# Two decoder layers in front of a diffusion block: the input loaded by token tile, rows normed by token tile, the second norm's turned rows by halves

## Chip, cores and metric

One core of a Trainium2 chip runs the whole program. The metric is device microseconds (us) of one launch, the median of several runs; less is better.

## The reference, cut to what matters

256 tokens of width 1024 pass through two layers (`first_block`) and then through a second block whose code is not touched. All inputs and outputs are float32. In each layer the rows are normed twice, and both norms are touched by the change:

```
def rms_norm(x, gain):
    xf = x.astype(jnp.float32)
    y = xf * lax.rsqrt(jnp.mean(xf * xf, axis=-1, keepdims=True) + NORM_EPS)
    return (y * gain.astype(jnp.float32)).astype(x.dtype)

h = x
for i in range(DEPTH):                       # DEPTH = 2
    a = rms_norm(h, attn_norm[i])            # the first norm
    proj = a @ w_in[i]
    ...                                      # three mixers
    h = h + mix @ w_out[i]
    f = rms_norm(h, ffn_norm[i])             # the second norm
    h = h + (jax.nn.silu(f @ w_ffn_gate[i]) * (f @ w_ffn_up[i])) @ w_ffn_down[i]
    h = h + jax.nn.sigmoid(h @ ple_w_gate[i]) * (p[i] @ ple_w_proj[i])
```

## The kernel before, in words

The kernel is written engine by engine: each engine has its own list of instructions in a fixed order, and engines meet only at semaphores. The 256 tokens are two tiles of 128 rows; `h3` holds them as [row, tile, feature], in SBUF for the whole program. Every large matrix product is made of three products of a high and a low float32r part (`triple`): ScalarE rounds a weight piece to its high part (`split_high`, L553, the copy on L559), VectorE subtracts it from the piece to get the low part (`split_low`, L561, L566), and TensorE waits for the low part. Weight pieces of 1 MB pass through a ring of four places; SyncE issues the load of a piece once the piece four before it has been used. Products collect in the two halves of the PSUM tensor `pg` (turns named in `GEMM`), small products and transposes in the two halves of `pm` (turns named in `M`): a turn may begin when the turn two before it, in the same half, has been read.

A norm of the rows has five steps, each on another engine:

1. ScalarE squares a tile with a running sum into one column of `ss` (`squares`, L2179). The event `e_ss` is set once, after the second tile.
2. VectorE forms mean plus epsilon for both tiles (L2905, at the layer boundary L2903), takes the reciprocal root of the two columns at once with eight dependent operations (`rsqrt`, L2834 to L2848), and scales the rows, one operation for each tile (L2909, `norm_rows`).
3. TensorE turns the scaled rows (`tr`, L2472), eight transposes of 128x128 for each tile. In the first norm a turn holds all eight of a tile (`tile_transposes`, turns `norm0_t0`, `norm0_t1`). In the second norm a turn holds four chunks of features of both tiles (`norm1_transposes`, turns `norm1a`, `norm1b`), and the loop runs over the tiles outside and over the turns inside, so that both turns are finished by the second tile.
4. ScalarE writes gain times the turned rows as high parts (L2193 for the first norm, L2202 for the second).
5. VectorE subtracts to get low parts (L2918 and L2929); the first products wait for them.

Four places in the program matter.

- The head of layer 0. SyncE issues the constants, the whole of x as one transfer (`loaded_h`), four pieces of `w_in`, and then some twenty small loads of parameters with the next pieces between them. ScalarE, VectorE and TensorE wait for `loaded_h`. ScalarE splits the first two pieces (`daq_0`, `daq_1`) before it writes high parts of rows. The projections come in the order daq, dak (96 products of 128x512), xbc0, xbc1, small, gqk, dav and so on.
- The second norm of either layer. `w_out`'s last products end with one addition for each tile into `h` (L3205); TensorE then makes the products of `plep` into the turns `pp_t0` and `pp_t1`, which ScalarE copies out (L2405). `norm1a` lies in the half of `pp_t0`, `norm1b` in the half of `pp_t1`. The first gate and up products (`gu0`) follow.
- The boundary between the layers. VectorE finishes the last quarter of `h` (L3244, L3246), tile by tile; ScalarE squares the last 256 features of each tile behind it. TensorE ends layer 0 with 24 products of 128x2 (`modulation_columns`, turn `modTb`), and VectorE reads that turn (`modulation_in`, L3033) before it starts the norm of layer 1.
- The end of layer 1, where the second block takes the sums of squares (`e_ss` again, L1631).

## Time and profile before

| | |
|---|---|
| median of 3 runs | 1866.68 us (1863.3 to 1868.4) |
| the profiled execution, its own time | 1867.29 us |
| its span in the profile | 1865.5 us |
| TensorE busy, matmuls | 1802.3 us, 97% of the span |
| VectorE, ScalarE busy | 1246.0 us (67%), 906.5 us (49%) |
| share of the chain that ended last: TensorE, VectorE, ScalarE | 84%, 6%, 3% |

The profile page gives shares over the whole span; the timeline of an engine lists its instructions in order of time, with the idle time before them and who ended it; the chain is followed back from the last instruction to what released each step. TensorE is nearly always busy, so what counts is the few places where it stands, and which engine it stands for.

### The profile page before, as it was taken

To read this page: it belongs to the slowest core of one execution; us is meant where nothing else is said; L and a number is where in the kernel's file an instruction comes from. 1 tells how busy PE (TensorE), PEld (TensorE's weight loads), DVE (VectorE), ACT (ScalarE), POOL (GpSimd) and SP (SyncE) were. 2 spreads that over 40 slices of the span, in tenths; PEclk is the share of its full clock that TensorE was granted. 3 is DMA by queue.
4 is the path that set the end of the run, shared out by engine and by line. 5 is a ranking of instruction groups with operands and counts; after the bars stand their busy time and mean duration, and the time that the engine had idled before them with its cause. 6 is when DMAs were issued, how large, how long until landed. Compare 5 with 4: busy or idle time off the path is not lost.

```text
span 1865.5 us, 30182 instructions
## 1 busy us (share of the span) xinstructions
PE 1802.3 (97%) x12082; PEld 1630.1 (87%) x12082; DVE 1246.0 (67%) x1635; ACT 906.5 (49%) x1095; POOL 25.6 (1%) x32
## 2 busy tenths in 40 slices
PE   6999999999999999999999999999999999999998
PEld 5877899988987799989989999898999977899886
DVE  5877655545788665546386766667676785576784
ACT  5665433434574533335453445445444544465772
POOL 2000000001000000000000000000000000000000
PEclk9999999998999999999999999999999999999999
DMA  8568578554558566652322221222222122352012
GB/s 196 172 203 271 147 186 198 184 178 142 182 181 271 159 181 181 192 193 82 106 75 58 75 62 57 70 68 69 60 77 58 57 91 91 108 175 74 24 51 107
DMA packets 273243, 238.40 MB, mean 128 GB/s; under 512 B 32288, under 2 KB 242240, under 8 KB 272848
## 3 DMA queue, kind: packets, MB, share of 16 engines
q1 hardware_dynamic: 271872, 233.21, 41.3%
q0 software_dynamic: 1232, 3.25, 0.7%
q8 instruction: 98, 1.61, 0.4%
q14 instruction: 41, 0.34, 0.1%
HBM read 235.39 MB, written 1.05 MB: 127 GB/s over the span
## 4 chain that ended last, share of the span: by engine, by line
PE 84%; DVE 6%; ACT 3%; DVEq 2%; issue 2%; DMA 1%; ACTq 1%; SPq 1%
PE pg L2469 34%; PE pg L1224 32%; PE pm L1224 11%; PE pm L2469 4%; PE pm L1227 2%; DMA ring<-in_w_in 1%; DVE ring_r L566 1%; PE pm L2472 1%; DVEq L1689 1%; ACT ring_r L559 1%; DVE work L1700 1%; DVE ring_r L1653 0%; DVE ring L1687 0%; SPq L2081 0%; ACT work L810 0%
## 5 line engine op out<-in xcount | busy, mean ns | idle before, releaser
L566 DVE TENSOR_TENSOR ring_r<-ring,ring_r 128x2048 fp32r<-128x2048 f32 (+1 forms) x126 | 283.6, 2261 | 160.1 <-ACT ring_r L559 154.4
L2469 PE MATMUL pg<-ring_r,work_r 128*128 128x512 f32 (+1 forms) x1776 | 382.4, 373 | 5.3 <-DVEq L2944 2.9
L1224 PE MATMUL pg<-ring_r,work_r 128*128 128x256 f32 (+3 forms) x1792 | 382.2, 324 | 2.1 <-DVE work_r L1659 1.0
L2469 PEld LDWEIGHTS pg<-ring_r,work_r 128*128 128x128 f32 x1776 | 308.0, 190 | 67.1 <-issue 7.8
L1224 PE MATMUL pg<-ring_r 128*128 128x256 f32 (+3 forms) x1008 | 328.4, 326 | 4.8 <-DVEq L783 2.2
L1224 PEld LDWEIGHTS pg<-ring_r,work_r 128*128 128x128 f32 x1792 | 301.9, 191 | 26.8 <-issue 2.8
L2469 PE MATMUL pg<-work_r,ring_r 128*128 128x256 f32 x2688 | 318.7, 281 | 6.7 <-DVE ring_r L566 3.6
L2469 PEld LDWEIGHTS pg<-work_r,ring_r 128*128 128x128 f32 x2688 | 317.3, 188 | 8.2 <-DVE ring_r L566 4.5
L559 ACT ACTIVATE ring_r<-ring 128x2048 fp32r<-128x2048 f32 (+1 forms) x126 | 237.3, 1891 | 176.3 <-DMA ring<-in_w_ffn_up 72.1
L1224 PE MATMUL pg<-work_r,ring_r 128*128 128x512 f32 (+1 forms) x976 | 264.1, 360 | 0.5 <-DVEq L1654 0.5
L1224 PEld LDWEIGHTS pg<-ring_r 128*128 128x128 f32 x1008 | 191.9, 190 | 18.9 <-DVEq L783 3.1
L1224 PEld LDWEIGHTS pg<-work_r,ring_r 128*128 128x128 f32 x976 | 173.1, 189 | 27.0 <-DVEq L1654 0.8
L775 ACT ACTIVATE ring_r<-ring 128x1024 fp32r<-128x1024 f32 x80 | 85.0, 1063 | 66.1 <-DMA ring<-in_hg_w_in 56.5
L782 DVE TENSOR_TENSOR ring_r<-ring,ring_r 128x1024 fp32r<-128x1024 f32 x80 | 97.9, 1224 | 14.3 <-issue 7.0
L1700 DVE COPY_PREDICATED work<-work,pm 128x1024 f32<-128x1024 uint8 x64 | 85.3, 1332 | 22.6 <-issue 12.8
L1687 DVE TENSOR_TENSOR work<-work 128x1024 f32<-128x1024 f32 x56 | 66.1, 1223 | 42.4 <-PE pm L1224 41.4
L1687 DVE TENSOR_TENSOR ring<-ring,work 128x1024 f32<-128x1024 f32 x56 | 66.1, 1222 | 33.1 <-PE pm L1224 24.8
L1224 PE MATMUL pg<-work_r,work_r 128*128 128x256 f32 (+1 forms) x360 | 73.8, 323 | 0.0
L911 ACT ACTIVATE work<-pg 128x1024 f32<-128x1024 f32 x32 | 32.8, 1025 | 81.8 <-PE pg L1224 81.7
L929 ACT COPY prm<-ring 128x1024 f32<-128x1024 f32 x28 | 31.8, 1136 | 78.7 <-DVEq L1689 71.4
L1224 PE MATMUL pm<-work 128*128 128x128 f32 x544 | 68.6, 275 | 0.0
L929 ACT COPY prm<-work 128x1024 f32<-128x1024 f32 x28 | 31.9, 1139 | 69.0 <-DVEq L1689 67.2
(373 smaller groups left out, 2072.3 us busy)
## 6 DMA issues: line engine op xcount, KB each, us to landing
ring<-in_hg_w_in SPq DMA_DIRECT2D x80, 512.0 KB, 3.8
ring<-in_w_in SPq DMA_DIRECT2D x36, 1024.0 KB, 5.2
ring<-in_ada_w SPq DMA_DIRECT2D x24, 1024.0 KB, 7.6
ring<-in_w_ffn_gate SPq DMA_DIRECT2D x44, 512.0 KB, 4.0
ring<-in_w_ffn_up SPq DMA_DIRECT2D x44, 512.0 KB, 5.3
ring<-in_w_ffn_down SPq DMA_DIRECT2D x22, 1024.0 KB, 4.9
ring<-in_w_out SPq DMA_DIRECT2D x12, 1024.0 KB, 6.3
ring<-in_ple_w_gate SPq DMA_DIRECT2D x8, 1024.0 KB, 4.9
```

Of the source, the lines that this page charges most:

```text
L559: W.high_done(A.activation(hi, W.raw(i, name)[:, 0:hi.shape[1]], ACT.Copy))
L566: W.low_done(V.tensor_tensor(lo, W.raw(i, name)[:, 0:lo.shape[1]], W.hi(i, name).bitcast(f32), ALU.subtract))
L775: A.activation(HS.hi(name), HW.slot(name), ACT.Copy)
L782: V.tensor_tensor(HS.lo(name), HW.slot(name), HS.hi(name).bitcast(f32), ALU.subtract)
L911: HGEMM.release(A.activation(dst, HGEMM.buf(f"{name}{b}"), func, scale=scale), f"{name}{b}")
L929: A.copy(k_level.rearrange("p (n r m) -> p n r m", r=2, m=1 << lev), halves_of(b, KF, KB, lev))
L1224: return T.matmul(out_, lhsT, rhs, start=first, stop=last)
L1227: return T.transpose(out_, in_, ident)
L1687: V.tensor_tensor(ap[:, :, :, r, :], ap[:, :, :, r, :], dec[:, :, :, 1 - r, 0].unsqueeze(3).to_broadcast([P, 2, 512 // m, m]), ALU.mult)
L1689: event.set(dve.drain())
L1700: turns.release(V.copy_predicated(maps3, bc(mask3[:, lev, :], [J, P], 1), j3(turns.buf(name))), name)
L2469: return T.matmul(out_, lhsT, rhs, start=first, stop=last)
```

## The change

- The input is loaded in two transfers, one for each tile. The first adds to the constants' semaphore (the three engines wait for 32 there), the second to `loaded_h`.
- `e_ss` is set after each tile's squares: four times a layer in place of two.
- `norm_rows` goes through mean, root and scaling for tile 0 and then for tile 1. The root is `shrunk_rsqrt` on one column: six dependent operations instead of eight; what it leaves out is a constant factor, which the scaling operation multiplies back in as a second operation.
- At the boundary `modulation_in` for the `modTb` turn moves from before the norm of layer 1 to between its two tiles.
- In the second norm the loops over tiles and turns change places: `norm1a` gets four transposes of tile 0 and four of tile 1, then `norm1b`.
- In the head, ScalarE splits only `daq_0` before the rows' high parts; `daq_1` is split behind them, ahead of `dak_0`.

```diff
-        e_ss, ... = Event("squares_summed", 2), ...
+        e_ss, ... = Event("squares_summed", 4), ...
...
-            sp.dma_start(h3, d["x"][0].rearrange("(t p) n -> p t n", p=P)).then_inc(loaded_h, 16)
+            sp.dma_start(h3[:, 0], d["x"][0, 0:P]).then_inc(loaded_const, 16)
+            sp.dma_start(h3[:, 1], d["x"][0, P:S]).then_inc(loaded_h, 16)
...
-                if t == NT - 1 and last:
+                if last:
                     e_ss.set(act.drain())
+            act.wait_ge(loaded_const, 32)
+            squares(0)
             act.wait_ge(loaded_h, 16)
-            for t in range(NT):
-                squares(t)
-            split_high(act, 0, *w_in_pieces[:2])
+            squares(1)
+            split_high(act, 0, w_in_pieces[0])
...
                 if i == 0:
-                    split_high(act, i, w_in_pieces[2])
+                    split_high(act, i, *w_in_pieces[1:3])
...
                 def norm1_transposes():
-                    for t in range(NT):
-                        e_xn.wait(pe, i, 3 + t)
-                        for a, name in enumerate(("norm1a", "norm1b")):
-                            if t == 0:
-                                M.wait_free(pe, name, i)
+                    for a, name in enumerate(("norm1a", "norm1b")):
+                        M.wait_free(pe, name, i)
+                        for t in range(NT):
+                            if a == 0:
+                                e_xn.wait(pe, i, 3 + t)
                             for c in range(4):
                                 last = tr(...)
-                            if t == NT - 1:
-                                M.done(last)
+                        M.done(last)
...
+        SHRINK = -27.0 / 1024.0
+        def shrunk_rsqrt(dve, y, x, tmp):
+            V.tensor_scalar(y.bitcast(i32), x.bitcast(i32), -0.5, float(0x5F3759DF), ALU.mult, ALU.add)
+            dve.drain()
+            V.scalar_tensor_tensor(tmp, y, x, y, ALU.mult, ALU.mult)
+            dve.drain()
+            V.scalar_tensor_tensor(tmp, tmp, -10.0 / 3.0, tmp, ALU.add, ALU.mult)
+            dve.drain()
+            V.scalar_tensor_tensor(y, tmp, 5.0, y, ALU.add, ALU.mult)
+            dve.drain()
+            V.scalar_tensor_tensor(tmp, y, x, y, ALU.mult, ALU.mult)
+            dve.drain()
+            V.scalar_tensor_tensor(y, tmp, 0.5625 / SHRINK, y, ALU.add, ALU.mult)
+            dve.drain()
...
                 def norm_rows(turn):
-                    e_ss.wait(dve, i, turn)
-                    ...
-                    rsqrt(dve, rstd, n_b[:, 0:NT], n_a[:, 0:NT])
                     for t in range(NT):
-                        e_xn.set(V.tensor_scalar(xn3[:, t, :], h3[:, t, :], rstd[:, t:t + 1], None, ALU.mult))
+                        col = slice(t, t + 1)
+                        e_ss.wait(dve, i, 2 * turn - 1 + t)
+                        ...
+                        shrunk_rsqrt(dve, rstd[:, col], n_b[:, col], n_a[:, col])
+                        e_xn.set(V.tensor_scalar(xn3[:, t, :], h3[:, t, :], rstd[:, col], SHRINK, ALU.mult, ALU.mult))
+                        if i and turn == 1 and t == 0:
+                            modulation_in(1, i - 1)
...
-                if i + 1 < DEPTH:
-                    modulation_in(1)
```

TensorE's order at the second norm, before (layer 0; each row an instruction, what it writes and reads, its shape, what it waits for; `mixer_psum_free1` frees the half of `norm1a`, `mixer_psum_free0` that of `norm1b`):

```order
629 L2469 MATMUL pm<-ring_r,work_r_25624 128x512
630 L2472 MATMUL pm<-cst,work 128x128 [waits mixer_psum_free1,rows_normed]
631 L2472 MATMUL pm<-cst,work 128x128 x3
632 L2472 MATMUL pm<-cst,work 128x128 [waits mixer_psum_free0]
633 L2472 MATMUL pm<-cst,work 128x128 x3
634 L2472 MATMUL pm<-cst,work 128x128 [waits rows_normed]
```

And with the change:

```order
629 L2470 MATMUL pm<-ring_r,work_r_25624 128x512
630 L2473 MATMUL pm<-cst,work 128x128 [waits rows_normed,mixer_psum_free1]
631 L2473 MATMUL pm<-cst,work 128x128 x3
632 L2473 MATMUL pm<-cst,work 128x128 [waits rows_normed]
633 L2473 MATMUL pm<-cst,work 128x128 x3
634 L2473 MATMUL pm<-cst,work 128x128 [waits mixer_psum_free0]
```

The wait for the second tile's rows moves ahead of the wait for `norm1b`'s half of `pm`, and `norm1a` is complete after eight transposes instead of twelve.

VectorE's order at the boundary, before (`prm<-pm,prm` is `modulation_in`):

```order
264 L3246 TENSOR_TENSOR h<-h,work 128x256
265 L3033 TENSOR_TENSOR prm<-pm,prm 128x24 [waits mixer_psum_filled]
266 L2903 SCALAR_TENSOR_TENSOR work<-work 128x2 [waits squares_summed]
267 L2834 TENSOR_SCALAR work<-work 128x2
268 L2836 TENSOR_TENSOR work<-work 128x2
```

And with the change:

```order
276 L3267 TENSOR_TENSOR h<-h,work 128x256
277 L2929 SCALAR_TENSOR_TENSOR work<-work 128x1 [waits squares_summed]
278 L2855 TENSOR_SCALAR work<-work 128x1
279 L2857 SCALAR_TENSOR_TENSOR work<-work 128x1
280 L2859 SCALAR_TENSOR_TENSOR work<-work 128x1
281 L2861 SCALAR_TENSOR_TENSOR work<-work 128x1
282 L2863 SCALAR_TENSOR_TENSOR work<-work 128x1
283 L2865 SCALAR_TENSOR_TENSOR work<-work 128x1
284 L2934 TENSOR_SCALAR work<-h,work 128x1024
285 L2920 TENSOR_TENSOR prm<-pm,prm 128x24 [waits mixer_psum_filled]
286 L2929 SCALAR_TENSOR_TENSOR work<-work 128x1 [waits squares_summed]
```

Nothing stands between the last piece of `h` and the norm of tile 0 any more; the wait for `modTb` stands behind the scaled rows of tile 0.

ScalarE's order in the head, before:

```order
2 L2179 ACTIVATE work<-h 128x1024 [waits h_loaded]
3 L2179 ACTIVATE work<-h 128x1024
4 L559 ACTIVATE ring_r<-ring 128x2048 [waits weights_ready0]
5 L559 ACTIVATE ring_r<-ring 128x2048 [waits weights_ready1]
6 L2193 ACTIVATE work_r_4096<-pm,prm 128x128 [waits mixer_psum_filled,attn_norm_loaded]
```

And with the change:

```order
2 L2180 ACTIVATE work<-h 128x1024 [waits const_loaded]
3 L2180 ACTIVATE work<-h 128x1024 [waits h_loaded]
4 L559 ACTIVATE ring_r<-ring 128x2048 [waits weights_ready0]
5 L2195 ACTIVATE work_r_4096<-pm,prm 128x128 [waits mixer_psum_filled,attn_norm_loaded]
6 L2195 ACTIVATE work_r_4096<-pm,prm 128x128 x7
```

The split of `daq_1` (`weights_ready1`) has gone from between `daq_0` and the rows' high parts to behind the sixteen of them.

## Rows read from the trace of the kernel before

**Rows 1.** The page's first part: busy time of the engines.

```profile
PE 1802.3 (97%) x12082; PEld 1630.1 (87%) x12082; DVE 1246.0 (67%) x1635; ACT 906.5 (49%) x1095; POOL 25.6 (1%) x32
```

**Rows 2.** Timeline of TensorE, layer 0: start, duration, operation, count, idle and its releaser.

```profile
18.65 24.58 PE L2469 MATMUL pg<-ring_r,work_r 128*128 128x512 f32 x96 [0.98 <-DVEq L2921]
...
70.66 5.92 PE L2469 MATMUL pg<-work_r,ring_r 128*128 128x256 f32 x48 [1.55 <-DVE ring_r L566]
...
87.42 11.42 PE L2469 MATMUL pg<-ring_r,work_r 128*128 128x512 f32 x48
```

**Rows 3.** The chain in the head, in order of time: start, length, what.

```profile
18.65 13.43 PE pg L2469 x48
32.09 0.38 SPq L2059
...
40.98 7.93 DMA ring<-in_w_in
...
48.93 1.93 ACT ring_r L559
```

**Rows 4.** Timelines of SyncE's queue and of VectorE in the head.

```profile
31.45 0.43 SPq L2081 DMA_DIRECT2D prm<-in_ssd_d  x1
...
68.31 2.29 DVE L566 TENSOR_TENSOR ring_r<-ring,ring_r 128x2048 fp32r<-128x2048 f32 x1 [0.17 <-issue]
```

**Rows 5.** Timeline of TensorE at layer 0's second norm.

```profile
219.89 0.66 PE L2472 MATMUL pm<-cst,work 128*128 128x128 f32 x4
221.10 1.53 PE L2472 MATMUL pm<-cst,work 128*128 128x128 f32 x12 [0.55 <-ACT work L2405]
224.18 5.89 PE L2469 MATMUL pg<-work_r,ring_r 128*128 128x256 f32 x48 [1.55 <-DVEq L2934]
```

**Rows 6.** Timelines of VectorE and of ScalarE at the same place.

```profile
214.42 1.22 DVE L3205 TENSOR_TENSOR h<-h,pg 128x1024 f32<-128x1024 f32 x1 [0.24 <-PE pg L2469]
216.93 0.17 DVE L2905 TENSOR_SCALAR work<-work 128x2 f32<-128x2 f32 x1 [1.29 <-ACTq L2181]
...
219.08 1.42 DVE L2909 TENSOR_SCALAR work<-h,work 128x1024 f32<-128x1024 f32 x2
...
222.23 3.66 ACT L2202 ACTIVATE work_r<-pm,prm 128x256 fp32r<-128x256 f32 x8 [1.18 <-PE pm L2472]
226.05 5.53 ACT L559 ACTIVATE ring_r<-ring 128x2048 fp32r<-128x2048 f32 x3 [0.15 <-issue]
```

**Rows 7.** Timeline of TensorE at the boundary between the layers.

```profile
436.03 2.73 PE L2469 MATMUL pm<-cst,work 128*128 128x2 f32 x24
441.84 3.68 PE L2472 MATMUL pm<-cst,work 128*128 128x128 f32 x16 [3.08 <-DVE work L2909]
446.49 24.04 PE L2469 MATMUL pg<-ring_r,work_r 128*128 128x512 f32 x96 [0.97 <-DVEq L2921]
```

**Rows 8.** Timelines of VectorE and of ScalarE at the same place.

```profile
437.18 0.43 DVE L3246 TENSOR_TENSOR h<-h,work 128x256 f32<-128x256 f32 x1
...
438.91 0.15 DVE L2903 SCALAR_TENSOR_TENSOR work<-work 128x2 f32<-128x2 f32 x1
...
441.04 1.42 DVE L2909 TENSOR_SCALAR work<-h,work 128x1024 f32<-128x1024 f32 x2
...
443.91 4.88 ACT L2193 ACTIVATE work_r<-pm,prm 128x128 fp32r<-128x128 f32 x16 [3.69 <-PE pm L2472]
```

**Rows 9.** Stretches, TensorE: from:to, length, busy (count), granted clock, DMA share, GB/s.

```profile
439.20:439.60 0.40, 0.00 (x0) 0.85 1.05 404
...
449.50:450.00 0.50, 0.50 (x3) 0.78 0.00 0
```

**Rows 10.** Stretch at the second norm: PE, PEld, DVE, ACT, POOL busy, then clock, DMA.

```profile
222.60:224.20 1.60, 0.05 (x2) 0.05 (x1) 0.95 (x3) 1.40 (x5) 0.00 (x0) 1.00 1.18 320
```

**Rows 11.** Groups by line, VectorE: a two-operation scaling; count, busy, mean ns, idle.

```profile
L1663 DVE TENSOR_SCALAR work<-work 128x1024 f32<-128x1024 f32 x8 | 5.6, 694 | 6.3 <-ACTq L912 5.5 <-issue 0.7
```

More of the change, by code:

```diff
@@ L1630, in second_dve @@
             low = lambda n, b, *names: hg_low(dve, n, b, *names)
-            e_ss.wait(dve, DEPTH, 1)
+            e_ss.wait(dve, DEPTH, 2)
             V.tensor_tensor(st_a[:, NT:2 * NT], ss[:, 0:2], ss[:, 2:4], ALU.add)
@@ L2464, in _ @@
         def _(pe):
-            pe.wait_ge(loaded_const, 16)
-            pe.wait_ge(loaded_h, 16)
+            pe.wait_ge(loaded_const, 32)
             for i in range(DEPTH):
@@ L2891, in rope_tables @@
                 V.tensor_scalar(cosr, ang, lim, -lim, ALU.min, ALU.max).then_inc(sin_in, 1)
-            dve.wait_ge(loaded_const, 16)
-            dve.wait_ge(loaded_h, 16)
+            dve.wait_ge(loaded_const, 32)
             for i in range(DEPTH):
@@ L2898, in release, with modulation_in @@
                     M.release(ins, name)
-                def norm_rows(turn):
-                    e_ss.wait(dve, i, turn)
-                    if i and turn == 1:
-                        V.scalar_tensor_tensor(n_b[:, 0:NT], ss[:, 2:4], 1.0 / D, n_c[:, 0:NT], ALU.mult, ALU.add)
-                    else:
-                        V.tensor_scalar(n_b[:, 0:NT], ss[:, 0:2], 1.0 / D, EPS, ALU.mult, ALU.add)
-                    dve.drain()
-                    rsqrt(dve, rstd, n_b[:, 0:NT], n_a[:, 0:NT])
-                    for t in range(NT):
-                        e_xn.set(V.tensor_scalar(xn3[:, t, :], h3[:, t, :], rstd[:, t:t + 1], None, ALU.mult))
+                def modulation_in(k, layer):
+                    name, half = ("modTa", "modTb")[k], slice(12 * k, 12 * k + 12)
+                    M.wait_filled(dve, name, layer)
+                    src = M.buf(name)[:, 0:24].rearrange("p (c s) -> p c s", s=2)
+                    M.release(V.tensor_tensor(mods4[:, layer, half, :], src, mods4[:, layer, half, :], ALU.add), name)
+                def norm_rows(turn):
+                    for t in range(NT):
+                        col = slice(t, t + 1)
+                        e_ss.wait(dve, i, 2 * turn - 1 + t)
+                        if turn == 1 and i == 0 and t:
+                            dve.wait_ge(loaded_h, 16)
+                        if i and turn == 1:
+                            V.scalar_tensor_tensor(n_b[:, col], ss[:, 2 + t:3 + t], 1.0 / D, n_c[:, col], ALU.mult, ALU.add)
+                        else:
+                            V.tensor_scalar(n_b[:, col], ss[:, col], 1.0 / D, EPS, ALU.mult, ALU.add)
+                        dve.drain()
+                        shrunk_rsqrt(dve, rstd[:, col], n_b[:, col], n_a[:, col])
+                        e_xn.set(V.tensor_scalar(xn3[:, t, :], h3[:, t, :], rstd[:, col], SHRINK, ALU.mult, ALU.mult))
+                        if i and turn == 1 and t == 0:
+                            modulation_in(1, i - 1)
                 def norm0_low(gain, a_T):
@@ L3027, in _ @@
                 e_bc.set(dve.drain())
-                def modulation_in(k):
-                    name, half = ("modTa", "modTb")[k], slice(12 * k, 12 * k + 12)
-                    M.wait_filled(dve, name, i)
-                    src = M.buf(name)[:, 0:24].rearrange("p (c s) -> p c s", s=2)
-                    M.release(V.tensor_tensor(mods4[:, i, half, :], src, mods4[:, i, half, :], ALU.add), name)
                 def softmax(r):
@@ L3199, in _ @@
                 dve.drain()
-                modulation_in(0)
+                modulation_in(0, i)
                 low("wo4")
@@ L3260, in _ @@
                         dve.wait_ge(s2_sq, 1)
-                        modulation_in(1)
+                        modulation_in(1, i)
                         hg_norm(dve, 0)
```

3 lines of the change are left out of this document (1 added, 2 removed).

## The prediction, made before the changed kernel was run

> **What bounds the kernel now.** I read the page's busy line first: TensorE works 1802.3 of 1865.5 us [rows 1], so only some 63 us of the span are open to a change of this kind, and the question is where they lie. The list of waits and TensorE's timeline put them at a few seams; the change touches four, and each is bound by something else.
>
> The head of layer 0 looks like a chain of loads. TensorE runs its 96 daq and dak products from 18.65 [rows 2], but the chain goes another way: daq's 48 products end at 32.08, SyncE then issues one load, works through small parameters, issues the next piece at 40.98, that lands 7.93 us later, and ScalarE splits it at 48.93 [rows 3]. From there VectorE works through its list with no idle time above 0.2 us until the low part of gqk at 68.31, and TensorE waits 1.55 us for it at 70.66 [rows 2, 4].
>
> At the second norm (two such places, one per layer, alike within 0.1 us) TensorE has tile 0's four transposes for `norm1a` done at 220.55, waits 0.55 us for the other half of pm, runs the other twelve from 221.10, and then stands 1.55 us until the first gate and up product at 224.18 [rows 5]. ScalarE starts the high parts at 222.23, after eight of those twelve [rows 6]. Their end releases the splits at 226.05 [rows 6]; TensorE's second piece waits for them.
>
> At the boundary TensorE ends its 24 small products at 438.76, stands 3.08 us, turns rows from 441.84 and multiplies from 446.49 [rows 7]. VectorE had finished h at 437.61 but starts the norm at 438.91, behind the read of `modTb` [rows 8]. Here the clock matters too: 1.00 until about 439.4, then 0.50, and back during 449.5 to 450.0 [rows 9]: it fell 0.6 us after the last small product and rose 3.3 us after the first large one. Sixteen transposes take 3.68 us instead of the 2.04 that the pace of the second norm (12 in 1.53) would give, and 96 products take 24.04 instead of 2 x 11.42 = 22.84, the duration of 48 at full clock [rows 2, 5, 7].
>
> **The change part by part.** All starts below are of the profiled execution.
>
> *Second norm.* A chain of nine small operations runs from 216.93 to 219.08, 0.239 us each; the new one has seven, 1.67 us, and is walked twice (one column instead of two: I take the same time for each). Tile 0's chain need no longer wait for tile 1's squares. The last addition to h ends at 215.64 [rows 6]; with 0.1 us of drain the chain runs 215.74 to 217.41, the rows take 0.71 (half of 1.42) to 218.12, tile 1's chain ends at 219.79 and its rows at 220.50. Before, both tiles' rows were done at 219.08 + 1.42 = 220.50: five more operations, but the early start pays for them exactly. TensorE is held by its plep products until 219.89 anyway. Tile 0's four transposes end at 220.55, tile 1's four (0.128 each) at 221.06. ScalarE is free at about 221.08 (its copy released the transposes at 221.10) and starts high parts at 221.13 instead of 222.23: 1.10 us. `norm1b` is complete at 221.6 to 222.2, before ScalarE has used up `norm1a` (half of 3.66 us). Low parts, first product, and the splits at 226.05 all hang on these high parts, so they move by 1.10 as well; what is late next is still the split of gate and up's second piece, which follows ScalarE's own order, not a load (it waited 0.15 us there, for issue). Bounds: nothing if tile 1's rows come 1.1 us later than worked out, 1.15 if ScalarE's copy alone sets the start. Two layers: 2.2 us.
>
> *Boundary.* The norm's chain may start at the end of h, 437.6, instead of 438.91, and is 7/9 of 2.13, so 1.66: the first rows start at 439.26 instead of 441.04. The read of `modTb` moves behind them and finds its turn done (438.76), so its wait costs nothing. Tile 0's rows let TensorE begin 0.80 us after their start, as before, so at 440.06: 1.78 earlier. Tile 1's rows end at 439.26 + 0.71 + 0.1 + 1.66 + 0.71 = 442.44. With the clock down, tile 0's transposes take 1.84 and tile 1's run 442.5 to 444.3; ScalarE starts 2.07 after TensorE, 442.13, and the first product comes 2.58 behind that, 444.71 instead of 446.49 [rows 7, 8]. VectorE needs to be free at about 443.3 for the low parts and is. So 1.78 us. What follows in layer 1 is released by TensorE's own progress.
>
> Whether the clock falls is the open price. The Trainium skill, "TensorE: Matmul & The Clock Gate", section "Why this matters for your kernels", warns of idle gaps between bursts of matmuls, since the engine returns from them at the lower clock. By that rule alone the shorter wait here (1.3 us for 3.08) would leave the clock up, as the wait of 1.55 us at the second norm does [rows 5, 10], and the time would be the 1860.5 worked out below. The row says otherwise: the clock had fallen 0.6 us into the wait, straight behind products of two columns which stay as they are [rows 7, 9]. I take the row, and count no change of the 1.2 us lost in the products.
>
> *Head.* One split of 1.93 us [rows 3] leaves ScalarE's way to the rows' high parts, and tile 0 starts before tile 1 has landed; TensorE may begin up to some 1.9 us earlier. But the load that daq's end releases at 32.09 stands behind the issue of small loads until 31.45 + 0.43 = 31.88 [rows 4]. So 0.2 us can come through, and TensorE will stand longer before gqk instead (1.55 becomes some 3 us, partly at earlier pieces). The second transfer of x adds one issue of about 0.4 us ahead of the `w_in` pieces; bounds +0.2 and -0.4, value 0.1 gained. daq_1's low part must be ready before daq's second half, 6 us after the first product; its split now ends behind sixteen high parts of 4.88 us [rows 8], so it is close, with 1.7 us of slack in the chain behind it.
>
> *The scaling with two operations.* VectorE's two-operation form with constants takes 0.694 us on the same tile size [rows 11], faster than the 0.71 that I use, so nothing; the upper bound is the 1.22 us of the addition into h [rows 6]. The extra drains of ScalarE stand ahead of waits for h and cost nothing.
>
> **The sum:** 2.2 + 1.78 + 0.1 = 4.1 us. The profiled execution took 1867.29 us, 0.6 above the median of the runs; 4.1 less is 1863.2 for it, and 1862.6 for the median.
>
> **The rivals.**
>
> - The clock stays up at the boundary. Tile 0's transposes take 0.9 less, and the products 1.2 less: 2.1 more gained, 1860.5. For it: the wait is less than half as long. Against: the fall in rows 9 came too early for the wait.
> - The head's 1.9 us arrive, because the loads move up with TensorE: 1.8 more, 1860.8. For it: the chain does go through daq's end [rows 3]. Against: 0.2 us of play at SyncE [rows 4].
> - The norm by tiles does not pay: if the scaling takes 1.22 instead of 0.71, tile 1's rows come 1.0 later, each second norm keeps 0.1 and the boundary 1.3. That leaves 1.6 with the head, 1865.1. For it: no row has this form with a per-row factor and a constant on a large tile. Against: rows 11.
> - Slower: the clock falls at both second norms. There TensorE now turns sixteen tiles without a product between and then waits. At the boundary's prices a fall costs 1.2 us in the products and 1.8 on sixteen transposes, 3.0 in each layer, 6.0 in all, against 4.1 gained: 1.9 slower, 1868.6. It decides when the stretch between plep's last product and the first gate and up product is enough for a fall. Before, that stretch was 4.2 us with 2.1 idle and the clock stayed at 1.00 [rows 5, 10]; now it is some 3.1 us with 0.9 idle. So little speaks for it.
>
> **How the numbers follow.** Chances: the forecast 0.50, clock up 0.17, head arrives 0.10, norm does not pay 0.17, clock falls 0.06. The range takes in the first four and the scatter of a median (the runs shown lie 1.7 above and 3.4 below theirs): 1859.5 to 1865.6. Differences up to about 0.3%, 5.6 us, can't be told from none here. Beyond that on the fast side lie about half of clock up and of the head (0.13), and a quarter of the forecast where its scatter helps (0.13), together 0.27. On the slow side only a part of the last case, and what I have not thought of: 0.05. The rest, 0.68, is no difference that can be measured.
>
> **What would show it.** Right: ScalarE's high parts at the second norm start straight behind its copy of the second plep turn, with the wait of 0.55 us gone; the first product of layer 1 comes some 6.0 us after TensorE's last small product of layer 0, not 7.7; in layer 0, gqk's products start where they did, within 0.4 us. Wrong: gqk earlier by a microsecond or more, a clock of 1.00 throughout the boundary or of 0.50 at 222, rows of more than 0.8 us from the new scaling, or TensorE waiting for daq_1's low part.

## The result

Over 20 runs the changed kernel takes 1861.58 us (median; 1859.72 to 1863.69) and the kernel before 1866.62 us (1863.3 to 1868.4). The ratio is 0.9973, 95% interval [0.9967, 0.9979]: 5.0 us less. The profiled execution took 1860.28 us, its span is 1858.3.

The first part of the page of the changed kernel stands against [rows 1]:

```profile
PE 1800.8 (97%) x12082; PEld 1628.1 (88%) x12082; DVE 1248.5 (67%) x1655; ACT 905.6 (49%) x1095; POOL 25.6 (1%) x32
```

TensorE has the same 12082 instructions and works 1.5 us less; VectorE has 20 operations more. The rest is waiting, and it is read place by place.

**Head.** TensorE's timeline of the changed kernel, against [rows 2]:

```profile
16.90 23.95 PE L2470 MATMUL pg<-ring_r,work_r 128*128 128x512 f32 x96 [2.66 <-DVEq L2948]
...
53.42 11.57 PE L2470 MATMUL pg<-work_r,ring_r 128*128 128x256 f32 x96 [0.88 <-DVE ring_r L566]
65.55 2.96 PE L2470 MATMUL pm<-work_r,ring_r 128*24 128x256 f32 x24 [0.56 <-DVE ring_r L566]
...
70.83 1.41 PE L2470 MATMUL pg<-work_r,ring_r 128*128 128x256 f32 x6 [1.89 <-DVE ring_r L566]
```

The products start 1.75 us earlier (18.65 to 16.90), and the lead is gone at gqk: three waits for VectorE's low parts, 0.88, 0.56 and 1.89 us, where there was one of 1.55. gqk starts at 70.83 instead of 70.66.

**Second norm of layer 0.** Timelines of TensorE and of ScalarE, against [rows 5, 6]:

```profile
220.02 0.60 PE L2473 MATMUL pm<-cst,work 128*128 128x128 f32 x4
221.01 1.53 PE L2473 MATMUL pm<-cst,work 128*128 128x128 f32 x12 [0.39 <-DVE work L2934]
223.66 5.89 PE L2470 MATMUL pg<-work_r,ring_r 128*128 128x256 f32 x48 [1.11 <-DVEq L2961]
```

```profile
221.71 3.66 ACT L2204 ACTIVATE work_r<-pm,prm 128x256 fp32r<-128x256 f32 x8 [0.47 <-PE pm L2473]
```

The wait for the other half of `pm` is gone, but a new one of 0.39 us has its place: TensorE now waits for tile 1's rows. VectorE's timeline shows why they are late:

```profile
214.61 1.22 DVE L3226 TENSOR_TENSOR h<-h,pg 128x1024 f32<-128x1024 f32 x1 [0.24 <-PE pg L2470]
215.97 0.15 DVE L2931 TENSOR_SCALAR work<-work 128x1 f32<-128x1 f32 x1
...
216.45 0.22 DVE L2857 SCALAR_TENSOR_TENSOR work<-work 128x1 f32<-128x1 f32 x1
216.75 0.16 DVE L2859 SCALAR_TENSOR_TENSOR work<-work 128x1 f32<-128x1 f32 x1
...
217.77 0.75 DVE L2934 TENSOR_SCALAR work<-h,work 128x1024 f32<-128x1024 f32 x1
218.44 0.15 DVE L2931 TENSOR_SCALAR work<-work 128x1 f32<-128x1 f32 x1
...
220.21 0.75 DVE L2934 TENSOR_SCALAR work<-h,work 128x1024 f32<-128x1024 f32 x1
```

A chain, from its first operation to the scaling (L2934), takes 1.80 us for tile 0 (215.97 to 217.77) and 1.77 for tile 1. Two of its seven operations take `x` as a per-row factor (L2857, L2863): they last 0.22 us, and the next operation starts 0.30 us after their start instead of 0.24. Tile 1's rows end at 220.96; before, both tiles' rows ended at 220.50.

**Boundary.** Timelines of TensorE and of VectorE, against [rows 7, 8]:

```profile
435.50 2.74 PE L2470 MATMUL pm<-cst,work 128*128 128x2 f32 x24
439.86 1.97 PE L2473 MATMUL pm<-cst,work 128*128 128x128 f32 x8 [1.62 <-DVE work L2934]
442.38 1.97 PE L2473 MATMUL pm<-cst,work 128*128 128x128 f32 x8 [0.56 <-DVE work L2934]
444.50 23.51 PE L2470 MATMUL pg<-ring_r,work_r 128*128 128x512 f32 x96
```

```profile
437.00 0.15 DVE L2929 SCALAR_TENSOR_TENSOR work<-work 128x1 f32<-128x1 f32 x1
...
438.24 0.22 DVE L2863 SCALAR_TENSOR_TENSOR work<-work 128x1 f32<-128x1 f32 x1
438.81 0.16 DVE L2865 SCALAR_TENSOR_TENSOR work<-work 128x1 f32<-128x1 f32 x1 [0.35 <-issue]
439.05 0.75 DVE L2934 TENSOR_SCALAR work<-h,work 128x1024 f32<-128x1024 f32 x1
439.72 0.17 DVE L2920 TENSOR_TENSOR prm<-pm,prm 128x24 f32<-128x24 f32 x1
```

The norm starts straight behind `h`, and the read of `modTb` (L2920) waits for nothing. The wait of 3.08 us has become 1.62 and 0.56. The first product comes at 444.50 instead of 446.49; 0.53 of these 1.99 us were carried in (435.50 for 436.03). The chain holds a stop of 0.35 us ("issue": nothing in the profile releases it). Behind tile 0's rows ScalarE writes its high parts and VectorE its low parts:

```profile
441.92 4.87 ACT L2195 ACTIVATE work_r<-pm,prm 128x128 fp32r<-128x128 f32 x16 [2.23 <-PE pm L2473]
...
443.20 4.88 DVE L2945 SCALAR_TENSOR_TENSOR work_r<-pm,prm,work_r 128x128 fp32r<-128x128 f32 x16 [0.87 <-ACTq L2197]
```

The first product waits for the first four of tile 0's low parts; it starts 1.30 us after the first of them, here (443.20 to 444.50) as before (445.19 to 446.49). From the start of tile 0's scaling to the first product it is 5.45 us in both kernels (439.05 to 444.50, 441.04 to 446.49). So what this place gained is what tile 0's rows gained, and no more.

Stretches of TensorE (from:to, length, busy and count, clock, DMA share, GB/s):

```profile
436.00:446.00 10.00, 7.67 (x41) 0.69 0.40 132
446.00:456.00 10.00, 10.00 (x44) 0.97 0.35 107
```

The granted clock still fell to 0.50 (the lower of TensorE's two levels, 1.2 of 2.4 GHz), but was back sooner; the same two stretches read 0.67 and 0.81 before. The 96 products take 23.51 us for 24.04.

**The path of the gain** in these two executions: 0.52 us at the first gate and up product of layer 0, 1.99 at the first product of layer 1, 2.52 at the end of its 96 products, 2.27 at its plep products (638.15 to 635.88), 2.99 at its first gate and up product (648.11 to 645.12), 2.97 at the last pieces of the layers (839.90 to 836.93). The spans differ by 7.2 us. So 4.2 us more come after the layers, in code that the change doesn't touch. The two profiled executions show more than the medians do: before was profiled 0.7 us above its median, the change 1.3 us below.

### The profile page after: what moved, and what is told of

It is laid out like the page before. It is cut to its first block, busy times and chain, and to the rows that moved or that the text cites. A ratio compares the mean times of both kernels' runs of the same rounds, so it can differ in the third digit from the quotient of the medians.

```text
span 1858.3 us, 30228 instructions
## 1 busy us (share of the span) xinstructions
PE 1800.8 (97%) x12082; PEld 1628.1 (88%) x12082; DVE 1248.5 (67%) x1655; ACT 905.6 (49%) x1095; POOL 25.6 (1%) x32
## 4 chain that ended last, share of the span: by engine, by line
PE 84%; DVE 6%; ACT 3%; SPq 2%; DVEq 2%; issue 1%; ACTq 1%; DMA 1%
PE pg L2470 34%; PE pg L1224 33%; PE pm L1224 11%; PE pm L2470 3%; PE pm L1227 2%; SPq L2082 2%; DVE ring_r L566 1%; PE pm L2473 1%; ACT ring_r L559 1%; DVE ring_r L1653 1%; DVEq L1689 1%; DMA ring<-in_w_in 0%; DVE ring L1687 0%; DVE work L1700 0%; DMA ring<-in_w_out 0%
## 5 line engine op out<-in xcount | busy, mean ns | idle before, releaser
L1700 DVE COPY_PREDICATED work<-work,pm 128x1024 f32<-128x1024 uint8 x64 | 85.3, 1332 | 23.3 <-issue 13.2
L1687 DVE TENSOR_TENSOR work<-work 128x1024 f32<-128x1024 f32 x56 | 66.1, 1223 | 41.1 <-PE pm L1224 40.0
L1687 DVE TENSOR_TENSOR ring<-ring,work 128x1024 f32<-128x1024 f32 x56 | 66.1, 1222 | 31.5 <-PE pm L1224 25.5
```

Of the source, the lines that this page charges most:

```text
L1687: V.tensor_tensor(ap[:, :, :, r, :], ap[:, :, :, r, :], dec[:, :, :, 1 - r, 0].unsqueeze(3).to_broadcast([P, 2, 512 // m, m]), ALU.mult)
L1700: turns.release(V.copy_predicated(maps3, bc(mask3[:, lev, :], [J, P], 1), j3(turns.buf(name))), name)
```

## The experiments

Each timed kernel ran beside the kernel before on the same chip; the chips differ between the kernels, so two of these kernels are best compared by their ratios. "Layers end" is the start of TensorE's products behind the turn of `hT_t1` in layer 1; "rest" is from there to the end of the span, code that is the same in all of them.

| kernel | median us | ratio to before, 95% interval | layers end | rest |
|---|---|---|---|---|
| before; before_again | 1866.62; one run | 1 | 839.90; 840.21 | 1025.6; 1025.8 |
| the change; after_again | 1861.58; one run | 0.9973 [0.9967, 0.9979] | 836.93; 837.05 | 1021.4; 1021.5 |
| e_halves | 1863.54 | 0.9986 [0.9977, 0.9995] | 839.30 | 1023.0 |
| e_boundary | 1864.06 | 0.9992 [0.9983, 1.0001] | 837.89 | 1023.2 |
| e_head | 1864.66 | 0.9990 [0.9981, 0.9999] | 840.81 | 1022.9 |
| e_nohead | 1860.63 | 0.9973 [0.9964, 0.9983] | 836.44 | 1021.5 |
| e_two | 1860.89 | 0.9971 [0.9961, 0.9982] | 835.36 | 1021.2 |
| e_plain | 1863.25 | 0.9986 [0.9977, 0.9995] | 839.18 | 1023.2 |
| e_clock | 1860.29 | 0.9967 [0.9955, 0.9979] | 835.93 | 1022.0 |
| e_best | 1857.09 | 0.9964 [0.9950, 0.9978] | 834.68 | 1020.6 |
| e_pad | 1865.71 | 0.9998 [0.9989, 1.0007] | 841.37 | 1022.5 |
| e_pad2 | 1865.35 | 1.0001 [0.9992, 1.0010] | 839.64 | 1021.8 |

**1. Halves alone.** On the kernel before:

```diff
-    for t in range(NT):
-        e_xn.wait(pe, i, 3 + t)
-        for a, name in enumerate(("norm1a", "norm1b")):
...
+    for a, name in enumerate(("norm1a", "norm1b")):
+        M.wait_free(pe, name, i)
+        for t in range(NT):
+            if a == 0:
+                e_xn.wait(pe, i, 3 + t)
...
```

> The kernel before with one thing of the change: the turned rows of the second norm are made by halves (both tiles of norm1a, then both of norm1b). The norm stays one chain over two columns and two scalings, which ended at 220.50 in the profile of before. Theory (the change's norm by tiles costs the second norm 0.4 us, because its two chains end later than the old single one): ScalarE's high parts start at 221.13 +- 0.1 against 222.23 before and 221.71 after, so the first gate and up product comes 1.1 us earlier than before in each layer: 2.2 us less in all, about 0.8 us better than the second norms of the change. Rival (something else, such as TensorE's own pace or ScalarE's copy, sets the start): 0.7 us in each layer, as after, 1.4 us in all.

Its timelines of TensorE and ScalarE at the second norm:

```profile
219.82 2.22 PE L2472 MATMUL pm<-cst,work 128*128 128x128 f32 x16
223.03 5.91 PE L2469 MATMUL pg<-work_r,ring_r 128*128 128x256 f32 x48 [0.99 <-DVEq L2933]
...
221.09 3.66 ACT L2202 ACTIVATE work_r<-pm,prm 128x256 fp32r<-128x256 f32 x8 [0.19 <-PE pm L2472]
```

Sixteen transposes run through without a wait, ScalarE starts at 221.09, and the first product comes at 223.03: 1.15 us earlier than before, or 1.08 without the 0.07 us that this execution was already ahead (219.82 for 219.89). In layer 1 it is 1.07 (3.21 us from the first transpose to the first product, 4.28 before). By the ratio it is 2.6 us faster. The theory holds: the reordered transposes alone give the whole gain of this place, and the norm by tiles takes part of it away. The two-column operations started 1.1 us earlier here (434.89), slowed down while they ran (3.18 us for 2.73; the clock fell at about 437.0, before any wait), and the 96 products took 24.77 us, so in this execution the first layer's gain was used up at the boundary.

**2. Boundary alone.** On the kernel before, `norm_rows` by tile and with `shrunk_rsqrt` for the first turn of layer 1 alone:

```diff
+    if turn == 1 and i:
+        for t in range(NT):
+            ...
+            shrunk_rsqrt(dve, rstd[:, col], n_b[:, col], n_a[:, col])
+            ...
+            if i and t == 0:
+                modulation_in(1, i - 1)
+        return
...
-    if i + 1 < DEPTH:
-        modulation_in(1)
```

> The kernel before with only the first norm of layer 1 by token tile, with the shrunk root, and the read of modTb moved behind the first tile's rows. Theory: what the comparison of the two profiles gave for this place, 1.46 us at the first product and 0.53 us from a clock that comes back earlier, less 0.25 us given back in layer 1: 1.5 to 2.0 us less, and the time up to the end of the layers 1.7 us shorter. Rival (part of what was seen at the boundary hung on the earlier start of the products or on other parts of the change): under 1.2 us.

The two-column products start at 435.92 and the first product of layer 1 at 444.92: 9.00 us behind them, as in the change, against 10.46 before. That is 1.46 us, and the 96 products take 23.48. The layers end 2.0 us earlier. The time is 1.5 us less by the ratio, with an interval that just reaches no change: the trace bears the theory out, and the runs don't contradict it.

The 1.46 us are the same as in the change, but not by the same way. Here the chain of tile 0 has no stop and takes 1.78 us (437.41 to 439.19). Timelines of TensorE and VectorE behind it:

```profile
440.00 1.89 PE L2472 MATMUL pm<-cst,work 128*128 128x128 f32 x8 [1.34 <-DVE work L2936]
...
444.92 23.48 PE L2469 MATMUL pg<-ring_r,work_r 128*128 128x512 f32 x96 [0.42 <-DVEq L2960]
...
443.62 2.37 DVE L2957 SCALAR_TENSOR_TENSOR work_r<-pm,prm,work_r 128x128 fp32r<-128x128 f32 x8 [1.15 <-ACTq L2195]
```

VectorE begins tile 0's low parts 1.63 us after ScalarE begins the high parts (441.99), where the change and the kernel before take 1.28, and TensorE waits 0.42 us for them. These 0.35 us are of the size of the stop; that it is such a stop, covered by a wait, is not shown.

**3. Head alone, and the change without it.** The first takes only the three edits at the head (and the norm by tile for `turn == 1 and not i`); the second undoes them in the change:

```diff
-    sp.dma_start(h3[:, 0], d["x"][0, 0:P]).then_inc(loaded_const, 16)
-    sp.dma_start(h3[:, 1], d["x"][0, P:S]).then_inc(loaded_h, 16)
+    sp.dma_start(h3, d["x"][0].rearrange("(t p) n -> p t n", p=P)).then_inc(loaded_h, 16)
...
-    split_high(act, 0, w_in_pieces[0])
+    split_high(act, 0, *w_in_pieces[:2])
```

> The kernel before with only the head of the change: x loaded by token tile, the first norm of layer 0 by tile with the shrunk root, and daq_1's split behind the rows' high parts. Theory: nothing or a little lost, gqk's first product 0.1 to 0.2 us later than before (the extra transfer's issue moves SyncE's list by as much), though the daq products start 1.7 us earlier. Rival (the products' earlier start is worth something further on): 0.5 us or more gained by the end of layer 0.

> The change without its part at the head: x loaded at once, the first norm of layer 0 over two columns, daq_1's split where it was. Theory (the head gives nothing that lasts): within 0.5 us of the change, 1861.6; gqk's first product of layer 0 at 70.5 to 70.9. Rival (the head alone measured 1.3 us less than before, so it gains as much here): 1862.6 to 1863.

In e_head the products start at 17.27, gqk at 70.94 and the layers end 0.9 us later than in the profile of before, yet the time is 1.9 us less by the ratio: its profile shows none of that in the layers. Without the head, the change keeps all of its gain (0.9973 both; gqk at 70.98). So the head is worth nothing that can be seen. In its one profile e_head is shorter than before only behind the layers (1022.9 for 1025.6), as the change is by 4.2 us; why is not shown.

**4. The second norm over two columns again.** In the change:

```diff
+    if turn == 2:
+        e_ss.wait(dve, i, 3)
+        V.tensor_scalar(n_b[:, 0:NT], ss[:, 0:2], 1.0 / D, EPS, ALU.mult, ALU.add)
+        dve.drain()
+        rsqrt(dve, rstd, n_b[:, 0:NT], n_a[:, 0:NT])
+        ...
+        return
```

> The change with one thing undone: the second norm is one chain over two columns again, with the root of before; its transposes stay by halves, and the head and the boundary stay as changed. Theory (the norm by tiles costs the second norm 0.4 us): first gate and up product of layer 0 at 223.1 to 223.2 instead of 223.66, in both layers alike, 0.8 us less than the change: about 1860.8 us against its 1861.6. Rival (the earlier arrival is given back at the boundary, where the clock falls in any case): no less than the change, 1861.6 +- 0.3.

Timeline of TensorE at layer 0's second norm, and at the boundary:

```profile
219.53 2.21 PE L2473 MATMUL pm<-cst,work 128*128 128x128 f32 x16
222.74 2.00 PE L2470 MATMUL pg<-work_r,ring_r 128*128 128x256 f32 x15 [1.00 <-DVEq L2969]
...
434.63 2.74 PE L2470 MATMUL pm<-cst,work 128*128 128x2 f32 x24
...
443.35 23.07 PE L2470 MATMUL pg<-ring_r,work_r 128*128 128x512 f32 x96
```

The transposes again run through, and the first product comes 3.21 us behind their start, 3.64 in the change: 0.43 us. In layer 1 it is 0.20 (3.42 for 3.62). By the ratios the time is 0.4 us less than the change's, but the two intervals overlap widely; the first product is the evidence.

The boundary is unchanged in this kernel, yet its first product comes 8.72 us behind the first two-column product, 9.00 in the change; in e_nohead it is 8.71. In both, VectorE's stop falls into tile 1's chain, and tile 0's takes 1.77 and 1.78 us.

**5. The root of before on one column.** In the change, the eight operations of `rsqrt`; the factor SHRINK is back inside them, so that the scaling has one operation again (excerpt):

```diff
-    V.scalar_tensor_tensor(tmp, y, x, y, ALU.mult, ALU.mult)
+    V.tensor_tensor(tmp, y, y, ALU.mult)
+    dve.drain()
+    V.scalar_tensor_tensor(tmp, tmp, -1.0, x, ALU.mult, ALU.mult)
...
```

> The change with the root of before on one column (eight operations instead of six, none with a per-row factor). Theory: a tile's chain takes 9 x 0.24 = 2.15 us instead of 1.80, so tile 1's rows at the second norm come 0.7 us later and eat the 0.7 us that the second norm keeps, in both layers; at the boundary the first product comes 0.35 to 0.7 us later: 1.8 to 2.1 us slower than the change, about 1863.5 us. Rival (the chain's length is covered by ScalarE's copy): within 0.5 us of the change.

TensorE waits 1.03 us for tile 1's rows at the second norm (0.39 in the change). From the first transpose there to the first product it takes 4.27 us in layer 0 and 4.63 in layer 1, against 3.64 and 3.62, so the norm by tiles then keeps nothing of the gain (4.29 and 4.28 before). The layers end 2.25 us later than in the change, but 1.00 of that was there at gqk already (71.83 for 70.83). By the ratios the time is 2.4 us above the change's. The shrunk root is what makes the norm by tiles bearable.

**6. TensorE kept busy at the boundary.** In the change, six idle products; those shown are the ones between the tiles:

```diff
+    def filler(layer):
+        mm(GEMM.buf("daq")[:, 0:512], ident, cst[:, 0:512])
...
     tile_transposes(f"norm0_t{t}", xn3, e_xn, 1, t)
+    if i and t == 0:
+        GEMM.wait_free(pe, "daq", i)
+        for _ in range(3):
+            filler(i)
```

> The change with six idle products added on TensorE at the boundary of the layers (128x512, constants only, into the buffer that the next products overwrite): three among the 24 two-column products, three between the transposes of the two tiles, so that TensorE waits less than 0.7 us at a time there. Theory (TensorE's lack of work at this place brings the clock down): the clock stays at 1.00 from 436 to 455, the sixteen transposes take 2.0 us instead of 3.9, the first product of layer 1 comes 0.8 us earlier, and its 96 products take 22.9 instead of 23.5 us: 1.4 us less than the change, about 1860.2. Rival (the two-column products bring it down whatever follows): the clock falls as before, and the time is that of the change or up to 0.4 us more.

The timeline of TensorE at the boundary, and its stretches:

```profile
439.74 1.10 PE L2470 MATMUL pg<-cst 128*128 128x512 f32 x2
440.68 1.04 PE L2473 MATMUL pm<-cst,work 128*128 128x128 f32 x8
441.55 2.74 PE L2470 MATMUL pg<-cst 128*128 128x512 f32 x6
444.13 1.04 PE L2473 MATMUL pm<-cst,work 128*128 128x128 f32 x8
444.92 22.58 PE L2470 MATMUL pg<-ring_r,work_r 128*128 128x512 f32 x96
```

```profile
436.00:446.00 10.00, 10.00 (x53) 1.00 0.41 134
446.00:456.00 10.00, 10.00 (x45) 1.00 0.34 105
```

The clock stays at 1.00, eight transposes take 1.04 us for 1.97, and the products 22.58 for 23.51. But an idle product runs as two instructions, 0.9 us in all, and the six stand in the way: the transposes start 0.82 and 1.75 us later than in the change, and the first product 0.42 later, where 0.8 earlier was expected. The layers end 1.0 us earlier than in the change; the time is 1.1 less by the ratios.

**7. Both, with shorter idle products.** The kernel of 4 with 192 columns among the two-column products and 256 between the tiles:

```diff
+    def filler(n):
+        mm(GEMM.buf("daq")[:, 0:n], ident, cst[:, 0:n])
```

> The change with its second norm as one chain over two columns (the norm by tiles undone there), and with idle products at the boundary that are short enough not to stand in the way: three of 192 columns among the two-column products, three of 256 between the transposes of the two tiles. Theory: the two gains add up, 0.7 to 0.8 us from the second norms and, since the clock stays at 1.00 and the transposes now start with their rows, 1.4 us or more at the boundary: first product of layer 1 about 8.0 us after the first two-column product (9.0 in the change), its 96 products in 22.6 to 22.9 us: 2.1 us or more less than the change, about 1859.3 us. Rival (shorter idle products let the clock fall): the time of the kernel with two columns, 1860.9.

```profile
435.69 0.95 PE L2470 MATMUL pm<-cst,work 128*128 128x2 f32 x8
...
439.77 1.09 PE L2473 MATMUL pm<-cst,work 128*128 128x128 f32 x8 [0.26 <-DVE work L2951]
440.70 1.46 PE L2470 MATMUL pg<-cst 128*128 128x256 f32 x6
442.58 1.09 PE L2473 MATMUL pm<-cst,work 128*128 128x128 f32 x8 [0.42 <-DVE work L2951]
443.73 22.56 PE L2470 MATMUL pg<-ring_r,work_r 128*128 128x512 f32 x96
```

This is TensorE's timeline of that kernel. The first product comes 8.04 us behind the first two-column product (9.00 in the change, 10.46 before) and the 96 take 22.56; the clock is 1.00 in both stretches. The ratio is 0.9964 [0.9950, 0.9978], 6.7 us less than before, and the layers end 2.25 us earlier than in the change. VectorE's stop falls into tile 1's chain here, as in e_two: against that kernel's 8.72 and 23.07 us the idle products give 0.68 us at the first product and 0.51 in the 96. It is the fastest kernel here; with five runs (1855.93 to 1861.63) and overlapping intervals, its lead on the change rests on the trace more than on the time.

**8. What comes after the layers.** One more profile of each kernel, and two with nothing but padding ahead of VectorE's list:

```diff
+    for k in range(32):
+        V.memset(n_a[:, k:k + 1], 0.0)
+    for k in range(32):
+        dve.drain()
     dve.wait_ge(loaded_const, 16)
```

> The kernel before once more, for one profile. The profile of before showed VectorE standing 7.13 us at the second block's loop, with the clock at 0.50 during 1702 to 1706; the kernel with only the halves has the same list on VectorE and stood 5.99 us there. Theory (this wait and the falls of the clock after the layers differ from one execution to the next, whatever the kernel): a wait of 4.4 to 6.5 us and a span some 1 to 2 us shorter than 1865.5. Rival (they belong to the code of before): 7.1 us again, and a fall near 1702.

> The changed kernel once more, for one profile. Theory (VectorE's short stop of 0.35 us inside the chain of tile 0 at the boundary belongs to the place of this instruction in the code): the stop stands at the same operation again, the kernel with idle products, which has the same list on VectorE, having shown it there too; VectorE stands 5.2 +- 0.4 us at the second block's loop. Rival (both come by chance): the stop elsewhere or nowhere.

> The kernel before with 24 one-column writes and drains ahead of VectorE's list, done by 6 us while VectorE waits for its first input in any case; they touch no other work and only move the rest of VectorE's list further on in its code. If the 2 us that the profile of after gained at the second block's loop (VectorE stood 7.13 us there before, 5.19 after, for nothing that the profile shows) come from where the code lies, this kernel shows another wait than 7.13 us at that place, and a time that differs from before by as much (0.5 to 3 us either way). If the wait is the same from run to run and belongs to the loop itself, 7.1 us and no change of the time (within 0.5 us).

> The kernel before with 32 one-column writes and then 32 drains ahead of VectorE's list, while it waits for its input in any case: like the padding of 24 and 24, in another amount. That one moved the list and showed 4.8 us at the second block's loop (before: 7.1 and 6.1 in two profiles, 6.0 in the kernel with the same list on VectorE), but had stops of 0.5 and 0.4 us inside the first norm's chain and lost what it gained. Theory (stops of VectorE go with places in its code, so that padding alone moves them): again under 5.5 us at the loop, stops at other operations, and a time 0 to 1.5 us less than before. Rival (the loop's wait was chance): 6 to 7 us at the loop.

VectorE's timeline at the second block's loop, in before_again and then in after_again (there with the stop at the boundary as its first line):

```profile
1168.96 1.23 DVE L1777 TENSOR_TENSOR work<-work,prm 128x1024 f32<-128x1024 f32 x1
1176.29 2.36 DVE L1687 TENSOR_TENSOR ring<-ring,work 128x1024 f32<-128x1024 f32 x2 [6.10 <-issue]
```

```profile
438.61 0.16 DVE L2865 SCALAR_TENSOR_TENSOR work<-work 128x1 f32<-128x1 f32 x1 [0.35 <-issue]
...
1165.16 1.23 DVE L1777 TENSOR_TENSOR work<-work,prm 128x1024 f32<-128x1024 f32 x1
1171.51 2.36 DVE L1687 TENSOR_TENSOR ring<-ring,work 128x1024 f32<-128x1024 f32 x2 [5.12 <-issue]
```

Between the two lines stands the jump back of the loop. The stop of 0.35 us stands at the same operation as in the first profile of the change; e_clock, with the same list on VectorE, has it there too, and in e_best, e_nohead and e_two it stands in tile 1's chain. So these stops belong to a place in the code. The loop is less clear. Three executions have VectorE's list of before (both of before and e_halves): 13.97 to 15.08 us from L1777 to the second pair of L1687. Eleven have a list that is longer: 12.6 to 13.4. Both paddings are among the eleven (13.4 and 13.2; in e_pad2, and in e_plain, what VectorE waits for there, 2.40 us, is TensorE), and yet the time of both is that of before: each of the two outcomes named for e_pad came half true, another wait (4.80 us for 7.13) and no change of the time. Of before_again, the wait (6.10 us) came within what was expected, but not the span: 1866.0 us, no shorter than the first profile's 1865.5, and the clock was low again near 1702. The change's 4.2 us in the rest came again in the second pair of profiles (1025.8 and 1021.5). The rest of every other kernel lies between 1020.6 and 1023.2, so the two profiles of before have the longest. The granted clock goes with a part of it: in 1695 to 1710 and 1725 to 1740 it was 0.89 and 0.77 in both profiles of before, 1.00 and 0.95, then 1.00 and 0.91 in the two of the change, and in the others between 0.89 and 1.00, and between 0.77 and 1.00. What sets it in an execution was not found.

## Why the prediction was right in size, and where its steps failed

It said 1862.6 us, 1859.5 to 1865.6; 1861.58 was measured. Its sum was 4.1 us, measured 5.0. But the changed places give 3.0 in the trace; the terms did not come out as worked out. It gave 0.68 to a difference that can't be measured, by a scatter of 0.3% taken from three runs; over 20 runs the interval of the 0.27% excludes no change.

- **Second norm: the mechanism was right, the term mis-sized.** 2 x 1.10 became 2 x 0.7: 0.69 in layer 0 (0.52 and the 0.17 that was carried in), 0.72 in layer 1. What failed is "1.67 us, and is walked twice ... I take the same time for each". The chain of seven was priced at the pace of the old nine, none of which has a per-row factor; it takes 1.80. Tile 1's rows came at 220.96, 0.29 later than worked out when the 0.17 of the head is taken off, and TensorE waited 0.39 for them. "The early start pays for them exactly" left no room for that. e_halves (both layers) and e_two (layer 0) show that 1.1 us is there when the norm stays whole.
- **Boundary: 1.78 became 1.46.** The path was right: `modTb` costs nothing, and behind tile 0's rows the transposes, ScalarE and the first product follow as worked out (0.81, 2.06 and 2.58 us; 0.80, 2.07 and 2.58 said). What failed is "7/9 of 2.13, so 1.66": the chain took 2.05 us. Of the 0.39, 0.12 are the per-row factors (1.78 in e_boundary) and 0.27 the stop in VectorE's code. 0.07 came back, as the norm began 1.50 us after the first two-column product instead of 1.57. Where the stop falls into tile 1's chain (e_nohead, e_two), the place gives 1.75 and 1.74, nearly what was said; so that it is 1.46 here hangs on where VectorE's list happens to stop.
- **The clock.** "I count no change of the 1.2 us lost" was wrong by half. It fell, as the rows said. But it came back sooner: the 96 products took 23.07 to 23.51 us in five of six executions with the new boundary (24.09 in the sixth), and 24.04 to 24.77 in five of six with the old (22.57 in e_pad2, where it was back before they began). How much of this the change did is a tendency of six executions against six, since the two sets overlap. The Trainium skill, "TensorE: Matmul & The Clock Gate", section "Why this matters for your kernels", warns of long idle gaps between bursts of matmuls; by that rule alone, as the prediction had it, the shorter waits of the change (1.62 and 0.56 us) would have left the clock up. They did not, it was 0.50 from 439.9 on, and the measurement decides. With products in the waits, as in e_clock and e_best, the granted clock is 1.00 throughout.
- **What brings the clock down.** My reading, that the two-column products do, is not settled. For it: in e_halves and after_again the clock fell while these products still ran (at about 437.0 and 437.4; they ran to 438.07 and 438.47), before any wait. In the change it fell later, at about 439.8, 1.5 us into the wait. And in e_clock and e_best idle products stand among the two-column ones as well as behind them, so no run tells whether these products or the wait behind them decide. The rival "clock stays up" (2.1 us) did not come about by the change; filled, as e_best against e_two shows, the place gave 0.7 us at the first product and 0.5 in the products.
- **Head: +0.1 expected, 0.17 later measured.** Both are nothing beside the scatter of gqk's start (70.13 to 71.35 in seven profiles with the old head, 70.20 to 71.83 in seven with x loaded by tile). The bound by SyncE's play was the right reason, and the rival of 1.8 us was rightly held low. TensorE's longer wait before gqk came as said, spread over three waits.
- **Scaling with two operations:** 0.75 us with the write, 0.67 from its start to the next operation, as taken; the rival of 1.22 did not come.
- **The slower rival** (a clock that falls at the second norms) did not come: the trace has no half-speed transposes there (twelve in 1.53 us), and the granted clock was 1.00 from 219 to 226.
- **What the sum did not have:** about 2 of the measured 5.0 us arise after the layers (an estimate: 5.0 by the medians less the 3.0 of the trace). That the sum still came within 0.9 us of the result is in part luck, two errors of opposite sign. Whether the change moves that rest for good (VectorE's list is longer, the loop lies elsewhere) or by the hour at which the work arrives stays open; paddings that moved the list alone gave no time.

Of what was said would show it: the wait of 0.55 us is gone, gqk starts within 0.4 us, the first product of layer 1 comes 6.26 us after the last small product (6.0 said, 7.7 before). ScalarE's high parts do not start straight behind its copy, but 0.47 us later: there the second norm's step shows itself wrong.

## What to carry to other kernels

Where one engine hands a tile's rows to another, ask which of the two parts of an edit gives the gain: here the order of sixteen transposes gave 1.1 us at each second norm, and splitting the chain before them cost 0.4 of it. A chain of tiny dependent operations is priced operation by operation, by form, not by the pace of another chain. Then ask which of two tiles the next engine waits for first: at the boundary only tile 0's chain counted. At a seam that is bound by waits on every side, TensorE's spare time can be filled with short products of constants that keep its clock up, if they end before the work that they bridge.

## What the runs showed of the hardware

- A one-column `scalar_tensor_tensor` with a per-row factor lasts 0.22 us and holds the next dependent operation for 0.30; with constants 0.16 and 0.24.
- VectorE stops for some 0.3 to 0.5 us at fixed places of its straight code: 0.35 us at the boundary in both profiles of the change and in e_clock, and 0.42 to 0.51 at the same five operations (near 31, 109, 177, 283 and 697 us) in before, before_again and e_halves. At the loop's jump it stood 4.4 to 7.1 us with nothing to release it, in 12 of 14 executions. The Trainium skill, "Runtime: NRT & Kernel Launch", section "Instruction fetch mechanics", tells of a stall at a taken branch whose target must be fetched, and of the crossing of a block in straight code as mostly hidden. The loop would fit the first, but no run here shows a fetch; the 0.35 us inside a dependent chain, if it is such a crossing, was not hidden.
- A 128x512 product in plain float32 is two instructions and takes 0.9 us; 256 columns took 0.49 (1.46 for three).
- The granted clock can fall with TensorE busy: in e_halves it was 0.51 during 437.0 to 437.5, where two-column products filled the whole stretch. (In this trace the products ran from 434.89 to 438.07.)
- How long the clock stood at half at the same place differs from execution to execution. From the mean clock of 434 to 458 (24 us; the loss against 1.00, times two) it was 10.1 us in four of six with the old boundary (0.79), 13.4 in e_halves (0.72) and 6.7 in e_pad2 (0.86); with the new one 6.7 in five of six, 10.1 in after_again.
